# A hybrid decoder layer on eight cores: tile order at the start, softmax, weight parts and last tile rearranged

**Trace summary.** How to read it: one execution, slowest core, us unless ns; L and a number is a source line. 1 busy time by engine, 2 the same in 40 slices (tenths; PEclk the granted TensorE clock), 3 DMA queues, 4 the chain that set the end, 5 groups by cost and what they waited for, 6 DMA issues and landing times.

```text
span 1154.0 us, 14557 instructions; the slowest of 8 cores (1150.5 to 1154.0 us)
## 1 busy us (share of the span) xinstructions
PE 1118.6 (97%) x5532; PEld 539.8 (47%) x5532; DVE 475.0 (41%) x476; ACT 297.1 (26%) x476; POOL 74.3 (6%) x144
## 2 busy tenths in 40 slices
PE   4999989999999999999999999999999999999997
PEld 2566545455554444444444444444444444444443
DVE  4533555465666555553545622111334211111222
ACT  5333333424212323432212110111422121111111
POOL 1101000100100010001000101000000000000000
PEclk9999999999999999999999999999999999999999
DMA  8999962488499988345326553999976354200132
GB/s 235 172 174 214 170 110 51 83 177 137 90 151 221 258 149 180 54 103 110 70 42 108 88 145 99 195 192 165 172 169 191 101 128 73 37 1 1 43 116 97
DMA packets 77620, 146.34 MB, mean 127 GB/s; under 512 B 46427, under 2 KB 46427, under 8 KB 77040
## 3 DMA queue, kind: packets, MB, share of 16 engines
q0 software_dynamic: 20160, 77.64, 40.7%
q1 hardware_dynamic: 57248, 67.52, 20.9%
q10 hardware_dynamic: 144, 0.26, 0.1%
HBM read 185.27 MB, written 23.07 MB: 181 GB/s over the span
## 4 chain that ended last, share of the span: by engine, by line
PE 85%; DVE 5%; ACT 4%; issue 3%; DMA 2%; DVEq 0%; another core or an unknown queue 0%; ACTq 0%; SPq 0%; POOLq 0%
PE ps L228 85%; ACT tmp L406 2%; DVE tmp L382 2%; DVE smx L403 1%; DVE tmp L375 1%; DMA ring<-w_in 1%; ACT tmp L379 1%; DMA arena<-x 1%; DVE arena L387 0%; ACT hb L317 0%; PE ps L341 0%; ACT L406 0%; DVE smx L418 0%; DVE hb L423 0%
## 5 line engine op out<-in xcount | busy, mean ns | idle before, releaser
L228 PE MATMUL ps<-hA,ring 128*128 128x512 bf16 (+1 forms) x2496 | 509.8, 364 | 13.7 <-DVE tmp L375 3.5
L228 PEld LDWEIGHTS ps<-hA,ring 128*128 128x128 bf16 x2496 | 243.7, 98 | 271.2 <-issue 16.7
L228 PE MATMUL ps<-arena,ring 128*128 128x512 bf16 (+1 forms) x1600 | 332.6, 367 | 2.1 <-DVE arena L387 2.1
L228 PEld LDWEIGHTS ps<-arena,ring 128*128 128x128 bf16 x1600 | 156.8, 98 | 173.3 <-issue 5.2
L228 PE MATMUL ps<-arena 128*128 128x512 bf16 x832 | 181.2, 379 | 0.0
L616 DVE TENSOR_TENSOR arena<-ps,tmp 128x1024 bf16<-128x1024 f32 x44 | 53.9, 1225 | 230.3 <-PE ps L228 230.3
L228 PEld LDWEIGHTS ps<-arena 128*128 128x128 bf16 x832 | 81.4, 98 | 98.1
L612 ACT ACTIVATE tmp<-ps 128x1024 f32<-128x1024 f32 x44 | 45.1, 1025 | 255.5 <-PE ps L228 255.4
L457 DVE TENSOR_TENSOR tmp<-tmp 128x1024 f32<-128x1024 f32 (+6 forms) x40 | 49.2, 1230 | 42.0 <-ACT tmp L447 39.5
L228 PE MATMUL ps<-ring,arena 128*128 128x512 bf16 x256 | 57.9, 379 | 0.5 <-issue 0.5
L218 POOL DMA_DIRECT2D ring<-w_in x48 | 25.5, 537 | 432.3 <-PE ps L228 293.4
(11 more groups left out here) (83 smaller groups left out, 555.6 us busy)
## 6 DMA issues: line engine op xcount, KB each, us to landing
ring<-w_in POOLq DMA_DIRECT2D x48, 512.0 KB, 14.9
ring<-w_gate_up POOLq DMA_DIRECT2D x44, 512.0 KB, 12.7
arena<-x SPq DMA_DIRECT2D x32, 512.0 KB, 8.4
tmp<-x_scr SPq DMA_DIRECT2D x24, 512.0 KB, 4.6
x_scr<-arena SPq DMA_DIRECT2D x16, 512.0 KB, 3.2
out<-tmp SPq DMA_DIRECT2D x15, 512.0 KB, 2.9
arena<-w_down POOLq DMA_DIRECT2D x2, 2816.0 KB, 50.7
ring<-w_kv POOLq DMA_DIRECT2D x8, 512.0 KB, 21.4
```

The costliest lines, as they stand in the source:

```text
L228: ins = e.matmul(o, l, r, start=s0, stop=s1)
```

**Timings so far.**

| | before |
|---|---|
| median of 3 runs | 1154.98 us (1154.9 to 1155.33) |
| profiled execution | 1155.57 us, span 1154.0 us |
| TensorE busy | 1118.6 us, 97% |
| VectorE, ScalarE, GpSimd busy | 475.0, 297.1, 74.3 us |
| share of the chain that ended last | TensorE 85%, VectorE 5%, ScalarE 4%, issue 3%, DMA 2% |
| last matmul's first reader begins | 1147.42 us |

**Task.**

```python
h = rms_norm(x, norm_mix)
b_a, c_a, u_a, u_p, q_x, g_a, g_p, g_x = split(h @ w_in)          # 8 x 1024 columns
y_a = (b_a * causal_depthwise_conv(c_a * u_a, conv_w)) @ w_conv_out
y_p = grouped(multiscale_causal_pool(u_p), w_pool) * pool_scale   # windows 2, 4, 8, 16
y_x = memory_cross_attention(q_x, rms_norm(mem, norm_mem), w_kv) @ w_xattn_out   # 4 heads, softmax
merged = sigmoid(g_a) * y_a + sigmoid(g_p) * y_p + sigmoid(g_x) * y_x
x = x + merged @ w_out
h = rms_norm(x, norm_ffn)
x = x + (silu(h @ w_gate) * (h @ w_up)) @ w_down
return rms_norm(x, norm_final)
```

**Modification.** The first tiles get four steps of their own (square and root, scale, transposition, copy), and the program names their order one by one and chooses the copying engine. The first two units run in blocks of 404, 384 and 256 columns, and the copy of their result goes block by block. The first weight slot no longer waits for the first x tile. A softmax tile's reciprocal, scaling and transposition come at the beginning of the next tile's step, and the fold's pieces stand before the scores. w_down is loaded in eleven parts between the gate and up weights, which are asked for four columns ahead instead of two. The last tile's product is made in blocks of 512, 256 and 256 columns, its gain is multiplied in ahead of the root, and its scaling is shared between VectorE and ScalarE.

```diff
--- before.py
+++ after.py
@@ -245,6 +245,7 @@
             return kA(A_H, 8)
 
     H0, H1 = Half(0), Half(1)
+    FIRST = ((0, HALO + 3 * P), (HALO + 3 * P, 3 * P), (HALO + 6 * P, 2 * P))
     kHA = [("HA", t) for t in range(NT + 1)]
 
     class Unit:
@@ -256,8 +257,8 @@
             self.b = banks(self.n)
 
         def block(self, i):
-            step = B3 if self.halo else 512
-            a = i * step - (HALO if self.halo else 0)
+            off, step = FIRST[i]
+            a = off - HALO
             rhs, keys = self.src
             o = PS[:, (self.b + i) * 512:(self.b + i) * 512 + step]
             pe([(o, self.w(kc), rhs(kc, a, step), kc == 0, kc == KC - 1) for kc in range(KC)],
@@ -330,7 +331,7 @@
                                              op0=ALU.mult, op1=ALU.mult),
             skeys + [("st", 64 + c), ("gB", gi)], dkeys)
 
-    def transpose(b, dst, dkeys, rows=P, on_dve=False):
+    def trans_pe(b, rows=P):
         bk = banks(1)
         pt = bank(bk).bitcast(BF16).rearrange("p (k t) -> p k t", k=8)
         src = hbt(b)
@@ -341,10 +342,16 @@
                 ins = e.transpose(pt[:, kc, 0:rows], src[:rows, kc * P:(kc + 1) * P], ident[:rows, :rows])
             return ins
         plan.op("pe", fn, reads=[b.key(), ("ident",)], writes=kB(bk, 1))
+        return pt[:, :, 0:rows], kB(bk, 1)
+
+    def evac(pt, dst, dkeys, on_dve):
         if on_dve:
-            dve(lambda e: e.tensor_copy(out=dst, in_=pt[:, :, 0:rows]), kB(bk, 1), dkeys)
+            dve(lambda e: e.tensor_copy(out=dst, in_=pt[0]), pt[1], dkeys)
         else:
-            act(lambda e: e.activation(out=dst, in_=pt[:, :, 0:rows], func=AF.Copy), kB(bk, 1), dkeys)
+            act(lambda e: e.activation(out=dst, in_=pt[0], func=AF.Copy), pt[1], dkeys)
+
+    def transpose(b, dst, dkeys, rows=P, on_dve=False):
+        evac(trans_pe(b, rows), dst, dkeys, on_dve)
 
     def dma_transpose(b, dst, dkeys):
         src = hbt(b)
@@ -629,7 +636,7 @@
 
     cs = [None] * 4
     dve(lambda e: e.memset(tmp16[:, :], 1.0), [], [("tmp16",)])
-    cs[0] = conv_slots(0, (kXs(0), kXs(5), kXs(7)))
+    cs[0] = conv_slots(0, ((), kXs(5), kXs(7)))
     dve(lambda e: e.memset(ones, 1.0), [], [("T", 1)])
     for nb in range(2):
         b = banks(1)
@@ -642,42 +649,80 @@
     for mt in range(2):
         spd(xb(2 + mt), mem_d[mt * P:(mt + 1) * P, :], [], kX(2 + mt))
 
-    def a_tile(i):
-        rows = HALO if i == 0 else P
-        src, keys = (T[6][0:HALO, 0:D], [("T", 6)]) if i == 0 else (xs(i - 1), kXs(i - 1))
+    an = {}
+
+    def a_rows(i):
+        return HALO if i == 0 else P
+
+    def a_src(i):
+        return (T[6][0:HALO, 0:D], [("T", 6)]) if i == 0 else (xs(i - 1), kXs(i - 1))
+
+    def a1(i):
+        rows = a_rows(i)
+        src, keys = a_src(i)
         c = cols(1)
-        b = sq(src, keys, c, rows)
-        rstd(c, 1, rows)
+        an[i] = [sq(src, keys, c, rows), c]
+        act(lambda e: e.activation(out=stat[:rows, 32 + c:33 + c], in_=stat[:rows, c:c + 1], func=AF.Sqrt, bias=EPS,
+                                   scale=1.0 / D), [("st", c)], [("st", 32 + c)])
+
+    def a2(i):
+        rows = a_rows(i)
+        src, keys = a_src(i)
+        b, c = an[i]
+        dve(lambda e: e.reciprocal(out=stat[:rows, 64 + c:65 + c], in_=stat[:rows, 32 + c:33 + c]), [("st", 32 + c)],
+            [("st", 64 + c)])
         scale(hbt(b)[:rows, :], [b.key()], src, keys, c, 0, rows)
-        return b
-
-    def a_trans(b, i):
-        if i == 0:
-            transpose(b, HA[:, :, TOK0 - HALO:TOK0], [("HA", 0)], rows=HALO)
-        else:
-            transpose(b, HA[:, :, TOK0 + (i - 1) * P:TOK0 + i * P], [("HA", i)], on_dve=(i % 2 == 0))
-
-    pend = []
-
-    def a_step(i):
-        pend.append((a_tile(i), i))
-        if len(pend) > 1:
-            a_trans(*pend.pop(0))
-
-    for i in range(5):
-        a_step(i)
+
+    def ax(i):
+        an[i].append(trans_pe(an[i][0], a_rows(i)))
+
+    def ae(i, on_dve):
+        dst = HA[:, :, TOK0 - HALO:TOK0] if i == 0 else HA[:, :, TOK0 + (i - 1) * P:TOK0 + i * P]
+        evac(an[i][2], dst, [("HA", i)], on_dve)
+
+    a1(0)
+    a2(0)
+    a1(1)
+    a2(1)
+    ax(0)
+    ae(0, True)
+    a1(2)
+    a2(2)
+    ax(1)
+    ae(1, True)
+    a1(3)
+    ax(2)
+    ae(2, False)
+    a2(3)
+    ax(3)
+    ae(3, True)
+    a1(4)
+    a2(4)
     uc = [proj(cs[0][0], jj, H0, halo=True) for jj in range(2)]
     for u in uc:
         held.update(range(u.b, u.b + 3))
     uc[0].block(0)
-    a_step(5)
     uc[1].block(0)
-    a_step(6)
-    a_step(7)
+    a1(5)
+    a2(5)
+    a1(6)
+    a2(6)
+    ax(4)
+    ae(4, False)
+    ax(5)
+    ae(5, True)
+    a1(7)
+    a2(7)
+    a1(8)
+    a2(8)
+    ax(6)
+    ae(6, False)
     uc[0].block(1)
-    a_step(8)
+    ax(7)
+    ae(7, True)
     uc[1].block(1)
-    a_trans(*pend.pop(0))
+    ax(8)
+    ae(8, False)
     for u in uc:
         u.block(2)
     held.clear()
@@ -686,8 +731,11 @@
     plan.op("pool", lambda e: e.dma_start(out=atoms(42, 2), in_=w_pool_d.ap()), writes=kA(42, 2), dma=True)
     cs[1] = conv_slots(1)
     mem_b = []
-    conv_a(0, uc[0], 0)
-    conv_a(1, uc[1], 3)
+    for u, tb in ((uc[0], 0), (uc[1], 3)):
+        for i, (off, n) in enumerate(FIRST):
+            act(lambda e, u=u, tb=tb, i=i, off=off, n=n: e.activation(
+                out=T[tb][:, off:off + n], in_=PS[:, (u.b + i) * 512:(u.b + i) * 512 + n], func=AF.Copy),
+                kB(u.b + i, 1), [("T", tb)])
     for mt in range(2):
         c = cols(1)
         b = sq(xb(2 + mt), kX(2 + mt), c)
@@ -777,22 +825,28 @@
     load_gain(1, 3)
     s_pend = []
 
+    def s_tail():
+        if s_pend:
+            hf, o, i = s_pend.pop(0)
+            score_t(hf, o.finish(), i)
+
     def s_step(H, i):
-        score_t(H.hf, score(H, i).finish(), i)
+        s_tail()
+        s_pend.append((H.hf, score(H, i), i))
 
     folded = None
     for j in range(4, 8):
         k = 2 * (j - 4)
-        f1 = None
-        if j >= 6:
-            if j == 6:
-                folded = (slot_new(), slot_new())
-            f1 = (lambda w=j - 6: [fold_piece(0, sP0, sX0, folded[w], w, hlf) for hlf in range(2)])
-        conv_units(0, H0, j, cs[j // 2], [(lambda k=k: s_step(H0, k)), f1, (lambda k=k: s_step(H0, k + 1))])
-
-    def s_tail():
-        if s_pend:
-            score_t(*s_pend.pop(0))
+        if j == 6:
+            folded = (slot_new(), slot_new())
+
+        def f0(j=j, k=k):
+            if j >= 6:
+                for hlf in range(2):
+                    fold_piece(0, sP0, sX0, folded[j - 6], j - 6, hlf)
+            s_step(H0, k)
+
+        conv_units(0, H0, j, cs[j // 2], [f0, None, (lambda k=k: s_step(H0, k + 1))])
 
     def s_hook(j, pos):
         s_tail()
@@ -864,18 +918,20 @@
             if i + 3 < NT:
                 o_load(1, i + 3)
 
+    WD = (4, 5, 6, 8, 9, 10, 12, 13, 14, 16, 17)
+    LASTB = ((0, 512), (512, 256), (768, 256))
+
     def ffn(hf):
-        gu = [slot_load(w_gu_d[c]) for c in range(2)]
+        gu = [slot_load(w_gu_d[c]) for c in range(4)]
         cp, cq = [], []
         for c in range(NF):
-            if c + 2 < NF:
-                gu.append(slot_load(w_gu_d[c + 2]))
-            if hf == 0 and c in (9, 12):
-                q = 0 if c == 9 else 1
-                n = NF // 2
-                dst = atoms(NF + q * n, n)
-                plan.op("pool", lambda e, dst=dst, q=q, n=n: e.dma_start(
-                    out=dst, in_=w_down_d[:, q * n * D:(q + 1) * n * D]), writes=kA(NF + q * n, n), dma=True)
+            if c + 4 < NF:
+                gu.append(slot_load(w_gu_d[c + 4]))
+            if hf == 0 and c in WD:
+                q = 2 * WD.index(c)
+                dst = atoms(NF + q, 2)
+                plan.op("pool", lambda e, dst=dst, q=q: e.dma_start(out=dst, in_=w_down_d[:, q * D:(q + 2) * D]),
+                        writes=kA(NF + q, 2), dma=True)
             gu_g(c, gu[c])
             o1(hf, 2 * c)
             gu_u(c, gu[c])
@@ -901,8 +957,10 @@
                 pe(grp(range(NF - 2)), kA(0, NF - 2) + kA(NF, NF), kB(b, 2))
                 pe(grp([NF - 2, NF - 1]), kA(NF - 2, 2) + kA(NF, NF), kB(b, 2))
             elif last:
-                for nb in range(2):
-                    pe(grp(range(NF), (nb,)), kA(0, 2 * NF), kB(b + nb, 1))
+                b = banks(3)
+                for k, (c0, n) in enumerate(LASTB):
+                    pe([(PS[:, (b + k) * 512:(b + k) * 512 + n], actT[:, kc, i * P:(i + 1) * P], wdT[:, kc, c0:c0 + n],
+                         kc == 0, kc == NF - 1) for kc in range(NF)], kA(0, 2 * NF), kB(b + k, 1))
             else:
                 pe(grp(range(NF)), kA(0, 2 * NF), kB(b, 2))
             q = ydq.pop(0)
@@ -935,28 +993,38 @@
             spd(out_d[r0:r0 + P, :], y, [("T", q)], [("out", hf, i)])
 
     def final_tile(b, q, r0, i):
-        c = cols(2)
-        yk = [("y7", 0), ("y7", 1)]
-        for nb in range(2):
-            y = T[q][:, nb * 512:(nb + 1) * 512]
```

(50 more changed lines are left out.)

**Estimate beforehand.** TensorE, busy 97% of the span, was taken to bound the kernel, so only its waits could be won back. Terms 4 + 5 + 2 + 1.5 = 12.5 us gave about 1142.5 us, range 1138 to 1149.

**After the run.** New time over old: 0.9941, so faster.

The changed kernel takes 1148.71 us (median) against 1155.33 us on the same chip: ratio 0.9941, 95% interval 0.9922 to 0.9961. The ratios here use undisturbed executions alone. The profiled execution took 1148.71 us with a span of 1147.1 us. So 6.6 us came of the 12.5 us forecast.

The account below looks back on a forecast made before the run.

Parts of the forecast that it names:

- the start: First tiles and first two units: ordering copies by engine wins 5 to 6 us, net 4 us after waits for weights.
- the end: After the last matmul: half-size last block, one addition fewer and scaling on two engines save about 1.5 us.
- the softmax term: Softmax stretches: finishing a tile later lets VectorE go on, cutting TensorE's waits for the convolution's product and result; 5 us.
- The opposite outcome: First weight slot delays every x tile by 11 us, TensorE waits for later projections: about 1158 us; chance 0.03 slower.
- w_down's term: Feed-forward: eleven w_down parts and deeper prefetch remove TensorE's 2.0 us wait for gate and up weights; 2 us.

**Why the prediction was right in direction and half right in size.**

**The main cause.** The gain is the late finish of the softmax. Put alone into the kernel before, it takes the time from 1155.98 to 1147.87 us (ratio 0.9928, interval 0.9904 to 0.9952), as much as the whole change (0.9941, 0.9922 to 0.9961). Before, VectorE's queue held a softmax tile's reciprocal right behind its maximum, so it stood until ScalarE had made four exponentials, and the convolution's product behind it came late; TensorE then waited for a free bank or for the result. Rows of the kernel before:

```profile
122.80 7.17 PE L228 MATMUL ps<-hA,ring 128*128 128x348 bf16 x40 [0.92 <-ACT tmp L367]
...
144.93 0.18 DVE L418 RECIPROCAL smx<-smx 128x4 f32<-128x4 f32 x1 [2.80 <-ACT tmp L406]
...
146.42 1.24 DVE L375 TENSOR_TENSOR tmp<-ps,tmp 128x1044 f32<-128x1044 f32 x1
...
147.91 3.61 PE L228 MATMUL ps<-hA,ring 128*128 128x512 bf16 x16 [1.91 <-DVE tmp L375]
...
168.93 3.61 PE L228 MATMUL ps<-hA,ring 128*128 128x512 bf16 x16 [1.63 <-DVE tmp L375]
```

VectorE stands 2.80 us ahead of the reciprocal, the product (L375) begins at 146.4 us, and TensorE waits 1.91 us for the bank that it frees. With the late finish alone the product follows its matmuls, and TensorE does not wait:

```profile
145.43 1.25 DVE L375 TENSOR_TENSOR tmp<-ps,tmp 128x1044 f32<-128x1044 f32 x1 [1.97 <-PE ps L228]
...
147.17 3.62 PE L228 MATMUL ps<-hA,ring 128*128 128x512 bf16 x16
```

TensorE's stretch from the start to the output projection shrinks from 614.2 to 605.4 us.

**How the sum came out.** I forecast 1142.5 us and a range of 1138 to 1149; the measured 1148.71 us lies 0.3 us inside its upper end, and that it lies inside is partly luck. Of the four terms the start brought nothing instead of 4 us, w_down 0 to 1.3 us instead of 2, the end 1.0 us instead of 1.5; the softmax term brought 6.2 us instead of 5, and without that excess the time would have been about 1149.9 us, outside the range.

**The softmax term was too small.** I counted 5 us from the waits for the convolution's product and result. The late finish alone measured 8.7 us in the stretch, and the changed kernel keeps 6.2 of them. The reading held a wait too many: of the 3.5 us for the result, 0.85 us lie near 75 us, before the first exponential at 107 us, and stayed (0.92 us). I had left out the wait for ScalarE's copy of a unit, 0.9 us, and the price behind a wait: after TensorE had stood for 2.07 us near 497 us, its granted clock fell, and the matmuls behind took 1.7 us more than at full clock. Four waits of 0.92, 1.91, 1.63 and 2.07 us and these 1.7 us make 8.2 of the 8.7 us; the other 0.5 us are not accounted for.

**A step was missing: the fold's new place costs 2.5 us.** My sum had no term for it. In its new place the fold's second piece comes one projection unit after a softmax tile's scores on TensorE, and its PSUM banks are those that four exponentials still read: TensorE waits 0.92, 0.92 and 0.72 us for them, 2.6 us in all. With the old start and the fold at its new place the middle stretch takes 607.9 to 608.1 us; with the old start and the fold at its old place, both with the late finish, 605.3 to 605.5 us. What else differs between these two kernels (w_down, the last tile) acts later. So the changed kernel keeps 6.2 of 8.7 us. This cost belongs to the two moves together: with the fold in its new place and each softmax tile finished at once the stretch took 611.6 to 611.9 us, 2.3 us less than before.

**The start was to bring 4 us and brought none.** Putting the old start back into the changed kernel left 1148.53 us against 1148.71. Two steps failed. First, I took the blocks to follow the x tiles with 5 us of work each, but the new order puts the fifth tile's transposition behind both first blocks on TensorE (the 20 tokens count as the first tile), and the squares of the eighth and ninth tile behind that tile's copy on ScalarE: ScalarE stands 5.2 us, to 26.8 us, though the last x tile has landed by 23.2 us. TensorE then stands 3.3 us, and its granted clock falls: 0.67 to 0.83 over 30 to 40 us on the eight cores. The last blocks begin at 39.1 us, not at 30. Second, where the order was mended (the fifth tile's transposition between the two first blocks, the eighth tile's square ahead of the fifth's copy), the start ended 4.8 us earlier, at the full clock, and the time was only 1.0 us lower, 1147.71 against 1148.71 us, which is inside the interval: the stretch behind the start took 3.3 us longer, with waits of 1.4 to 3.2 us for the projections' weights on seven cores. On the slowest core it was 4.6 us, of which 2.45 us were the wait and 1.6 us a lower granted clock behind it (0.88 over 92 to 106 us). I had expected 1 to 2 us of that. Once the order is mended, late weights take back most of what it gains, and the clock adds to their price.

**The opposite outcome did not come.** The fear was that the first weight slot, loaded beside the x tiles, delays every one of them by 11 us. With the slot put back behind the first x tile the later tiles do come sooner, but the first block begins at 17.3 to 20.2 instead of 18.8 to 20.6 us on the eight cores, and the time, 1148.08 us, is not distinguishable from that of the changed kernel.

**w_down's term was read from one core.** The 2.0 us wait for gate and up weights stood in the profile of the slowest core. Of the eight cores of before, the stretch that holds it took 482.4 us on two, 480.7 to 480.9 us on two and 480.3 us on four; the core that started last, at 52.5 us, had no such wait and a span of 1153.5 us, 0.5 us under the slowest. So removing the wait alone could bring the time 0.5 us in that execution, not 2. With w_down in two parts and the weights two columns ahead put back into the changed kernel, the time was 1149.89 us with a ratio of 0.9941, the same as that of the change; its slowest core spent 1.3 us more in that stretch. So the part is worth 0 to 1.3 us.

**The end was nearly right.** I counted 1.5 us; the stretch behind the last addition took 6.6 to 6.9 us before and 5.4 to 5.7 us after, 1.0 us less, and the additional block costs 0.05 us of the stretch ahead.

On the profiled slowest cores the sum closes: start +2.66, middle -6.28, feed-forward -2.11, end -1.17 us, together -6.90 us, from 1154.0 to 1147.1 us. The starts of those two cores lie 2.66 us apart, where the medians of eight cores lie 1.0 us apart: in either kernel the start differs by 2.3 to 3.0 us from core to core.

What stays open: whether the new start without the fold's new place, or the mended order with weights asked for earlier, would add to the late finish. Neither was tried.

**What to carry to other kernels.**

Put the reading half of a two-engine exchange one step later in the queue of the engine that would wait for it, and then look at who inherits the buffer: an operation moved in between can end up waiting for the same exchange through its PSUM banks. Split the span of every core into stretches before summing waits, since a wait of the profiled core may not exist on the core that would be slowest without it. An earlier start is worth only as much as the weights that follow it can keep up with. And when a wait of TensorE is priced, look at the granted clock behind it: here 1.7 us of slower matmuls followed a wait of 2.07 us.

**What the runs showed of the hardware that I had not expected.**

The granted clock near 497 us turned on very little. After TensorE had stood still for 1.98 to 2.07 us (kernel before) the mean granted clock of 480 to 520 us was 0.96, on all eight cores; with waits of 1.90 to 1.96 us at the same place (softmax finished at once, fold moved) it was 1.00 on all eight, and without the wait 1.00 too. The length of the wait does not decide alone: where the order of the first tiles was mended, waits of 1.98, 2.01 and 2.45 us near 95 us were followed by a mean of 0.88 over 92 to 106 us on three cores, and one of 2.02 us on a fourth left it at 1.00. While it was low near 497 us, weight loads followed each other by 0.42 to 0.43 us (timeline of the kernel before):

```profile
498.10 0.15 PEld L228 LDWEIGHTS ps<-arena,ring 128*128 128x128 bf16 x1 [0.28 <-issue]
...
498.52 0.15 PEld L228 LDWEIGHTS ps<-arena,ring 128*128 128x128 bf16 x1 [0.27 <-issue]
```

That is one per matmul of 512 columns, against 217 ns afterwards: the 1.2 and the 2.4 GHz level. The Trainium skill, "TensorE: Matmul & The Clock Gate", section "Wait — 56ns, not 53.3ns?", gives 426.7 ns and 215.7 ns from start to start for 512 columns at the two levels; this trace agrees. Why the clock fell behind one wait and not behind another is not settled by these runs.
